# Last feed-forward part: split operands, weights moving 512 wide in up and down

### What is the reference?

```python
def conv_ffn(h, w_gate, w_up, dw_w, dw_b, w_down):
    g = causal_dwconv(h @ w_gate, dw_w, dw_b)        # 3 taps over positions
    return (jax.nn.silu(g) * (h @ w_up)) @ w_down    # D_FF = 2816

def reference(x, ...):
    for layer in range(DEPTH):                       # 2
        h = rms_norm(x, mix_norm_g[layer])
        x = x + (conv_attn_mixer(h, ...) if layer % 2 == 0 else gmlp_mixer(h, ...))
        h = rms_norm(x, ffn_norm_g[layer])
        x = x + conv_ffn(h, w_gate[layer], w_up[layer], ...)
    return x
```

### What does the change do?

The last part gets an order of its own. Gate stays as it was. Up works with the 128 own positions as stationary operand, split in `uh` and `ul`, and with the weights, split in `wh1` and `wl1`, moving 512 wide; its result has positions on the partitions, is scaled there by a column of roots, and is turned back by transposes. Down does the same with split hidden tiles and writes positions by features, on top of the residual, which matmuls against the identity put into PSUM. The output is stored as rows of positions. The two positions that the roll leaves over, those of the start of the sequence, are computed by core 7 in the two halo columns, for which earlier stages get small extra operations.

```diff
+SPLIT_AT = {2: (4, 5), 3: (6, 7)}
+for i in range(1, 5):
+    SPLIT_AT.update({4 * i: (8 * i, 8 * i + 1, 8 * i + 2), 4 * i + 1: (8 * i + 3, 8 * i + 4),
+                     4 * i + 2: (8 * i + 5, 8 * i + 6), 4 * i + 3: (8 * i + 7,)})
+POOL_LOW = (5, 7, 12, 15, 20, 23, 28, 31, 36, 39, 42)
+FIRST_SPLITS, LAST_SLOTS = 4, 4
...
+            sp.dma_start(liveB[:], live.partition_broadcast(P)).then_inc(live_in, 16)
...
-                sp.dma_start(ob[:, m0:m1, :], result[:, m0:m1, :]).then_inc(out_done, 16)
+                sp.dma_start(out[:, i * HALF:(i + 1) * HALF], result[:, i * HALF:(i + 1) * HALF]).then_inc(out_done, 16)
...
+            for i in POOL_LOW:
+                pool.tensor_tensor(wl1[i % LAST_SLOTS][:], ring[SLOT[pair]][:, half * 1024:(half + 1) * 1024],
+                                   wh1[i % LAST_SLOTS][:].bitcast(F32), ALU.subtract).then_inc(f_lop, 1)
...
+            def residual():
+                for m in range(KB):
+                    pe.matmul(bank(5 + m // 4, m % 4 * P, (m % 4 + 1) * P), x[:, m, 4:MIX], ident[:], start=m % 4 == 0, stop=False)
...
+            def last_up(j):
+                for t in range(group_size(j)):
+                    w = split_ready(("u", j, t // 2), t % 2)
+                    for kk in range(per):
+                        k, ks = per * t + kk, slice(kk * n, (kk + 1) * n)
+                        mm = passes(bank(up_bank(j), 0, n), (uh[:, k, :], ul[:, k, :]), (w[0][:, ks], w[1][:, ks]), k == 0, k == KB - 1)
+                    mm.then_inc(f_used, 1)
...
+                    mm = pe.transpose(bank(turned_bank(j), i * P, (i + 1) * P), ut[:, j % 2, i * P:(i + 1) * P], ident[:])
...
+            def last_down(b):
+                w = split_ready(("d", b // 2), b % 2)
+                pe.wait_ge(f_hidl, b + 1)
+                for half in range(2):
+                    ks = slice(half * HALF, (half + 1) * HALF)
+                    mm = passes(bank(5 + half), (hidh[:, b % 4, :], hidl[:, b % 4, :]), (w[0][:, ks], w[1][:, ks]), False, b == FB - 1)
+            for b in range(FB):
+                if up_at(b) is not None:
+                    last_up(up_at(b))
+                last_gate(b)
+                if up_at(b) is not None:
+                    last_turn(up_at(b))
+                if b >= LAG:
+                    last_down(b - LAG)
...
+            def last_split(i):
+                if i >= LAST_SLOTS:
+                    act.wait_ge(f_used, i - LAST_SLOTS + 1)
+                act.activation(wh1[i % LAST_SLOTS][:], ring[SLOT[pair]][:, half * 1024:(half + 1) * 1024], ACT.Copy).then_inc(f_hi, 1)
...
+            def gate_silu(b, n):
+                act.activation(tC[:, b % 2, 0:n - 2], tC[:, b % 2, 0:n - 2], ACT.Silu).then_inc(g_sile, 1)
+                act.activation(tC[:, b % 2, n - 2:n], tC[:, b % 2, n:n + 2], ACT.Silu).then_inc(g_silu, 1)
...
+            for b in range(FB):                 # ScalarE, last part
+                splits = list(SPLIT_AT.get(b, ()))
+                j = up_at(b)
+                if j:
+                    last_split(splits.pop(0)) if j < GROUPS - 1 else None
+                    if j < GROUPS - 1:
+                        last_split(splits.pop(0))
+                if j is not None:
+                    up_out_last(j)
+                gate_tap(FB + b, P)
+                if splits:
+                    last_split(splits.pop(0))
+                gate_silu(FB + b, P)
+                for i in splits:
+                    last_split(i)
+                if b == 1:
+                    hidden_high(0)
+                if b:
+                    hidden_high(b)
...
+            for b in range(FB):                 # VectorE, last part
+                splits = list(SPLIT_AT.get(b, ()))
+                j = up_at(b)
+                if j and j < GROUPS - 1:
+                    last_low(splits.pop(0))
+                    last_low(splits.pop(0))
+                gate_rows(FB + b, P, 2, (f_gate, b + 1))
+                gate_taps(FB + b, P)
+                for i in splits:
+                    last_low(i)
+                due.append(b)
+                if b:
+                    for d in due:
+                        hidden(d)
+                        hidden_low(d)
+                    due = []
```

More of the change, by code:

```diff
@@ L62, with group_size, up_at, low_count @@
 T_FFN1 = T_GO + 2 * KB
-NT = T_FFN1 + 3 * FB
-NPAIRS = NT // 2
+P_FFN1 = T_FFN1 // 2
+GROUPS, LAG = (FB + 3) // 4, 3
+def group_size(j):
+    return min(4, FB - 4 * j)
+def up_at(b):
+    return 0 if b == 1 else b // 4 if b and b % 4 == 0 else None
+LAST, SPLIT = [], []
+for b in range(FB + LAG):
+    if b < FB and up_at(b) is not None:
+        j = up_at(b)
+        LAST += [("u", j, i) for i in range(group_size(j) // 2)]
+        SPLIT += [(("u", j, t // 2), t % 2) for t in range(group_size(j))]
+    if b < FB and b % 2 == 0:
+        LAST.append(("g", b // 2))
+    if b >= LAG:
+        if (b - LAG) % 2 == 0:
+            LAST.append(("d", (b - LAG) // 2))
+        SPLIT.append((("d", (b - LAG) // 2), (b - LAG) % 2))
+LAST_PAIR = {what: P_FFN1 + i for i, what in enumerate(LAST)}
+NPAIRS = P_FFN1 + len(LAST)
+SPLIT_PAIR = [(LAST_PAIR[what], half) for what, half in SPLIT]
+SPLIT_OF = {key: i for i, key in enumerate(SPLIT)}
+SPLIT_AT = {2: (4, 5), 3: (6, 7)}
+for i in range(1, 5):
+    SPLIT_AT.update({4 * i: (8 * i, 8 * i + 1, 8 * i + 2), 4 * i + 1: (8 * i + 3, 8 * i + 4),
+                     4 * i + 2: (8 * i + 5, 8 * i + 6), 4 * i + 3: (8 * i + 7,)})
+SPLIT_AT.update({18: (37, 38), 19: (39,), 20: (40, 41), 21: (42, 43)})
+POOL_LOW = (5, 7, 12, 15, 20, 23, 28, 31, 36, 39, 42)
+FIRST_SPLITS, LAST_SLOTS = 4, 4
+def low_count(i):
+    return sum(1 for n in range(i + 1) if (n in POOL_LOW) == (i in POOL_LOW))
 EARLY = 3
@@ L95, in last_tile @@
 def last_tile(n):
[L96 to L100, removed]
+    i = n - T_FFN0 // 2
+    if 0 <= i < 3 * FB // 2:
+        b = 2 * (i // 3)
+        return ffn_tiles(T_FFN0, b + i % 3)[1] if i % 3 < 2 else ffn_tiles(T_FFN0, b + 1)[2]
     return 2 * n + 1
@@ L216, in program @@
         r_f = r_q
[L217 to L221, removed]
+        tG = at("tG", r_f, [P, 2, MIX + 2])
+        tC = at("tC", r_f + 8 * (MIX + 4), [P, 2, MIX])
+        tU = at("tU", r_f + 16 * (MIX + 4), [P, 2, OUT])
+        hid = at("hid", r_f + 24 * (MIX + 4), [P, 2, OUT])
+        hidl = at("hidl", r_f + 16 * (MIX + 4), [P, 4, P], F32R)
+        assert 4 * 4 * P <= 16 * (MIX + 4)
+        r_g = r_f + 32 * (MIX + 4)
         vm = at("vm", r_g, [P, GB, OUT])
@@ L237, in program @@
         assert r_le <= r_hb, (r_le, r_hb)
-        result = at("result", r_g, [P, KB, OUT])
+        hidf = at("hidf", r_le, [P, 2, P])
+        assert r_le + 8 * P <= r_hb, (r_le, r_hb)
+        r_split1 = (r_g, r_g + 8 * GB * OUT, r_g + 12 * GB * OUT, r_k)
+        wh1 = [at(f"wh1_{i}", o, [P, 1024], F32R) for i, o in enumerate(r_split1)]
+        wl1 = [at(f"wl1_{i}", o + 4096, [P, 1024], F32R) for i, o in enumerate(r_split1)]
+        uh = at("uh", r_g + 4 * GB * OUT, [P, KB, P], F32R)
+        ul = at("ul", r_g + 4 * GB * OUT + 4096, [P, KB, P], F32R)
+        result = at("result", r_g + 4 * GB * OUT, [P, D])
+        ut = at("ut", r_k + 8192, [P, 2, HALF])
         PAIR = 8192
@@ L314, in norm_cols, with up_bank, turned_bank, low_sem @@
             return (0, MIX) if n == 1 else (2, MIX)
+        def up_bank(j):
+            return 2 + j % 2
+        def turned_bank(j):
+            return (4, 7)[j % 2]
+        def low_sem(i):
+            return (f_lop if i in POOL_LOW else f_lo), low_count(i)
         def down_bank(m):
@@ L337, in load @@
                     before = max(i for i in range(n) if SLOT[i] == SLOT[n])
-                    if T_K // 2 <= before < T_OUT // 2:
+                    what = LAST[before - P_FFN1] if before >= P_FFN1 else None
+                    if what and what[0] == "g":
+                        sp.wait_ge(f_gate, 2 * what[1] + 2)
+                    elif what:
+                        for half in range(2):
+                            sp.wait_ge(*low_sem(SPLIT_OF[what, half]))
+                    elif T_K // 2 <= before < T_OUT // 2:
                         sp.wait_ge(w_lo, 2 * (before - T_K // 2) + 2)
@@ L372, in _ @@
                 load(n)
[L373 to L376, removed]
-                sp.dma_start(ob[:, m0:m1, :], result[:, m0:m1, :]).then_inc(out_done, 16)
-            sp.wait_ge(out_done, 48)
+            for i in range(2):
+                sp.wait_ge((res_done, res_done2)[i], 1)
+                sp.dma_start(out[:, i * HALF:(i + 1) * HALF], result[:, i * HALF:(i + 1) * HALF]).then_inc(out_done, 16)
+            sp.wait_ge(out_done, 32)
         @block.gpsimd
@@ L443, in _ @@
                     norm_sum(n, m)
+            for i in POOL_LOW:
+                pair, half = SPLIT_PAIR[i]
+                pool.wait_ge(f_hi, i + 1)
+                pool.tensor_tensor(wl1[i % LAST_SLOTS][:], ring[SLOT[pair]][:, half * 1024:(half + 1) * 1024],
```

(183 more changed lines are left out.)

89 lines of the change are left out of this document (65 added, 24 removed).

### Where does the old version spend its time?

The page is one execution under the profiler, slowest core; times in us unless marked ns, Lnnn a source line. Parts: engine busy times, 40 slices in busy tenths (PEclk is TensorE's granted clock), DMA queues, the critical chain, the costliest instruction groups (busy, mean ns, idle before and its releaser), DMA issues.

```text
span 493.7 us, 9105 instructions; the slowest of 8 cores (489.3 to 493.7 us)
## 1 busy us (share of the span) xinstructions
PE 470.9 (95%) x3842; PEld 452.6 (92%) x3842; DVE 194.2 (39%) x581; ACT 133.8 (27%) x279; POOL 34.2 (7%) x79
## 2 busy tenths in 40 slices
PE   4989999999998999999999999999999999999992
PEld 3989996767998999999999999999999999999991
DVE  3459866877123323223324223552113322332331
ACT  4358535543523111111113312212112111111110
POOL 4000000000017600000000200000110000000000
PEclk9999999999999999999999999999999999999997
DMA  8999323312499999999999999999996999900004
GB/s 228 333 336 310 125 85 97 96 29 85 130 306 334 327 333 334 327 339 331 332 340 332 336 338 340 333 334 333 303 313 191 285 293 301 287 15 1 1 0 43
DMA packets 19112, 117.69 MB, mean 238 GB/s; under 512 B 2176, under 2 KB 3456, under 8 KB 5888
## 3 DMA queue, kind: packets, MB, share of 16 engines
q1 hardware_dynamic: 18352, 115.48, 73.4%
q10 hardware_dynamic: 720, 1.64, 1.2%
HBM read 116.58 MB, written 0.53 MB: 237 GB/s over the span
## 4 chain that ended last, share of the span: by engine, by line
PE 86%; DVE 4%; DMA 4%; ACT 3%; issue 1%; DVEq 0%; SPq 0%
PE ps L457 44%; PE ps L715 16%; PE ps L462 11%; PE ps L807 6%; DMA ring<-wstream 4%; PE ps L677 3%; DVE acc L1077 1%; PE ps L550 1%; PE ps L662 1%; PE ps L573 1%; PE ps L772 1%; PE ps L584 1%; ACT L1004 1%; DVE wl L1038 0%; DVE hn L1203 0%
## 5 line engine op out<-in xcount | busy, mean ns | idle before, releaser
L457 PE MATMUL ps<-hn,ring 128*128 128x130 f32 (+1 forms) x1920 | 226.4, 276 | 1.5 <-issue 0.9
L457 PEld LDWEIGHTS ps<-hn,ring 128*128 128x128 f32 x1920 | 220.4, 191 | 2.4 <-issue 1.2
L715 PE MATMUL ps<-hid,ring 128*128 128x130 f32 x704 | 85.6, 275 | 1.5 <-DVE hid L1236 1.5
L715 PEld LDWEIGHTS ps<-hid,ring 128*128 128x128 f32 x704 | 81.9, 191 | 1.8 <-issue 1.8
L1008 ACT ACTIVATE tC<-tG,par 128x130 f32<-128x130 f32 x44 | 21.8, 495 | 148.6 <-DVE tG L1225 148.6
L1225 DVE TENSOR_TENSOR tG<-ps,rstdN 128x132 f32<-128x132 f32 (+1 forms) x44 | 13.0, 295 | 120.5 <-PE ps L457 115.8
L1077 DVE SCALAR_TENSOR_TENSOR acc<-a,par,acc 128x132 f32<-128x132 f32 x120 | 33.7, 350 | 0.3 <-ACT acc L849 0.3
L807 PE MATMUL ps<-u,ring 128*128 128x130 f32 x256 | 28.8, 275 | 0.0
L807 PEld LDWEIGHTS ps<-u,ring 128*128 128x128 f32 x256 | 28.7, 190 | 0.0
L457 PE MATMUL ps<-hf,ring 128*128 128x162 f32 (+1 forms) x128 | 20.5, 325 | 7.3 <-DMA ring<-wstream 7.3
L457 PEld LDWEIGHTS ps<-hf,ring 128*128 128x128 f32 x128 | 19.8, 214 | 7.5 <-DMA ring<-wstream 7.5
(11 more groups left out here) (174 smaller groups left out, 424.8 us busy)
## 6 DMA issues: line engine op xcount, KB each, us to landing
ring<-wstream SPq DMA_DIRECT2D x101, 1024.0 KB, 21.6
xr<-xo SPq DMA_DIRECT2D x4, 608.0 KB, 16.1
bm<-bias ACTq DMA_DIRECT2D x5, 320.0 KB, 3.2
ring<-wstream SPq DMA_DIRECT2D x2, 512.0 KB, 7.8
ringk<-wstream SPq DMA_DIRECT2D x1, 1024.0 KB, 17.1
ringv<-wstream SPq DMA_DIRECT2D x1, 1024.0 KB, 20.7
bm<-bias SPq DMA_DIRECT2D x3, 320.0 KB, 20.1
wspr<-wsp SPq DMA_DIRECT2D x1, 512.0 KB, 4.3
```

The source lines that it names most:

```text
L457: mm = pe.matmul(out, weights(n, half, k), src[:, k, c0:c1], start=k == 0, stop=k == KB - 1)
L715: mm = pe.matmul(down_bank(m), weights(pair, b % 2, m), hid[:, b % 2, :], start=b == 0 and m % 3 == 0, stop=last)
```

### How fast was the old version?

| what | value |
|---|---|
| time, median of 3 runs | 492.82 us (492.72 to 492.95) |
| profiled execution: its own time, its span | 495.41 us, 493.7 us |
| granted clock, all cores | 0.994 to 0.998 of full speed |
| busy in the span: PE, DVE, ACT, POOL | 95%, 39%, 27%, 7% |
| chain that ended last: PE, DVE, DMA, ACT | 86%, 4%, 4%, 3% |
| L1225 DVE, gate rows out of PSUM | 295 ns each |
| L1008 ACT, last tap | 495 ns each |
| L1227 and L1229 DVE, other taps | 355 and 359 ns each |
| L1010 ACT, SiLU | 312 ns each |

### What was expected?

TensorE was taken to bound the last feed-forward part. From 492.8 us, less 14.5 (TensorE) and 4.5 (end), plus 1 (small operations) and 4 (stalls), came 478.8 us; most likely 478.5 us, range 472 to 486.

### What happened to the run time?

Run time went up by 4.0%.

The changed kernel takes 512.75 us (511.67 us the fastest) against 492.88 us before, a ratio of 1.040, interval 1.037 to 1.043: 4% slower. The profiled execution of the kernel before was 2.5 us above its median, so differences between profiled executions are smaller than between medians.

A forecast was written before the change was run, and what follows sets the result against it.

The forecast's parts named there:

- TensorE's own work: Last feed-forward part: up and down's 78.8 us become 60 us of passes plus 4.3 us transposes and residual, saving about 14.5 us.
- The end: Last store: 130 KB in 520-byte pieces took 8.7 us, 320 KB in long rows 3.2 us; 4.5 us saved.
- Small operations ahead: Small operations in front of the layer norm and the first feed-forward part, adding about 1 us.
- The stalls: Last part: about 3.4 us of work per engine against TensorE's 4.6 us a block, hand-overs making tiles late, 4 us in all.
- strongest way to slower: Last part: chain of splits, taps, SiLU, hidden split takes 6 us a block, not 5.4, adding 13 us, about 502; slower 0.04.

### Why was the prediction wrong?

The prediction was 478.5 us with 472 to 486, faster with a chance of 0.94; measured were 512.75 us, 4% slower. The main cause: the low halves of the split weights (the weight less its high half), which VectorE and GpSimd make, reach TensorE late. With the low halves of the weights left out after the first four, and everything else in place, the kernel took 480.9 us, a ratio of 0.972 to the kernel before, where the changed one has 1.040.

**TensorE's own work: right.** The prediction replaced 78.8 us of up and down by 60 us of passes and 4.3 us of transposes and residual, a saving of 14.5 us. With no weight splits beyond the first four the last part took 105.4 us against 119.3 us before, 13.9 us less, with TensorE busy throughout. The low clock isn't the price of these passes: in that run the clock stayed full through the whole part on all eight cores. Two small sums were a little off, without weight for the forecast: the row prices give 4.2 us and not 4.3 for transposes and residual, and with them TensorE's work is 4.7 us a block and not 4.6.

**The end: right in kind, a little small.** Predicted were 4.5 us for storing 2 KB rows instead of 520-byte ones, from a load of 320 KB as the nearest row. From the last matmul to the end of the span it went from 8.6 us to 3.1 us in the mean of the eight cores, 5.5 us less, with the last store landing in 2.1 us instead of 5.2 to 9.0.

**Small operations ahead: about right.** Predicted was 1 us. The last part starts 0.7 us later in the mean of the eight cores (0.7 us earlier on core 5, 2.0 us later on core 0).

**The stalls: the step that failed.** The prediction gave each supplying engine "about 3.4 us of work in a block for which TensorE needs 4.6 us", and so put all stalls at "4 us in all". Against the run without weight splits, the last part of the changed kernel is 29.8 us longer on core 5 (135.2 against 105.4) and 34.9 us on core 0. Three things were left out of the step.

1. *An average over unlike blocks.* TensorE doesn't need 4.6 us in each block; it needs 3.2 us in three of four and about 9.2 us in the one with the up group. VectorE and ScalarE take their work of a block in a fixed order, with a wait for each other at each hand-over. From gate rows to gate rows VectorE took 3.9, 5.6 and 5.1 us for the three short blocks. They fall behind there, and can't catch up in the long one, since their next operation needs a gate that TensorE does behind the up group. A group of four blocks then takes 23.8 us, where TensorE's work is 18.7 us (measured without weight splits) and the kernel before took 21.4 us. VectorE has about 14.3 us of work of its own in it (six subtracts of 1.25 us and four blocks of 1.7 us), or 3.6 us a block, near the 3.4 predicted. Even with the 3.0 us for which GpSimd holds it, it isn't full, so the group is limited by the order and the hand-overs and not by load alone. Making every split two places earlier, with six buffers, took TensorE's waits for weights from 22.5 to 2.5 us on core 5 and put 12.9 us of waits for ScalarE's copy of the up group in their place. That kernel took 503.3 us, ratio 1.019.

2. *GpSimd's subtracts were never priced.* They take 2.37 us against VectorE's 1.25, and hold VectorE: its subtract of the hidden block, 0.29 us alone, takes 1.5 or 2.0 us when it starts during one, twice in each group. Leaving out these eleven alone gave a ratio of 1.004 and a group of 21.5 us; leaving out VectorE's alone gave 1.018 and a group of 21.9 us at the full clock. Moving GpSimd's eleven to VectorE still gave 1.026, as VectorE then has two more in every group. The Trainium skill, page "SBUF — State Buffer", section "SBUF: two separate sides", says that VectorE and GpSimd have a port pair in common that one of them holds for a whole instruction, and that a VectorE operation with two SBUF inputs has to wait for a GpSimd operation that reads SBUF. The trace agrees: `hidl`, the subtract of the hidden block, with two SBUF inputs, ends 0.15 us after GpSimd's subtract, and `hidf`, the multiply ahead of it with one input in PSUM, keeps its 0.29 us inside one.

3. *The clock.* TensorE's clock falls to 1.2 GHz now and then after its waits: behind a wait of 3.19 us the passes of core 0 start 0.42 us apart instead of 0.23. Core 0 has 20.0 us of the last part at the low level, core 5 has 6.8 us, and core 0 is 5.1 us longer in this part. By that rate, 0.39 us for each us more at the low level, the low clock makes up about 8 us of core 0's part, an estimate. The Trainium skill, page "TensorE: Matmul & The Clock Gate", section "Part 1: The HAM clock gate", says that the clock is gated by how busy TensorE was. The traces agree in the main: without waits for low halves the clock was full through the part on all eight cores, and with them it fell on most cores. That a given wait lowers the clock isn't shown. Core 5 has one of 3.15 us, after which its passes keep 0.23 us, and with GpSimd's subtracts alone left out two of the eight cores kept the full clock through the part in spite of 12 us of waits.

For core 0 this gives 105.4 + 22.4 of waits for low halves + about 8 for the clock, 136 of 140.3 us. The other 4 to 5 us were not followed up.

The prediction's strongest way to slower, a chain of 6 us a block on the other engines and 502 us, was the true mechanism and nearly the true size: 23.8 us a group is 5.95 us a block. It got a chance of 0.04 since the sum of busy times was taken for the length of the chain, though the prediction had named the hand-overs. It still fell 10.7 us short. The clock, which it didn't have, would make up about 8 us of this by the estimate above.

What stays open: how the loss divides between GpSimd's latency and its hold on VectorE. No run separated them. Nor was an order tried in which VectorE has work during the up group, so it isn't shown that such an order would reach the 480 us.

### What carries over to other kernels?

When work moves from TensorE to a supply chain on other engines, lay out one whole period of the schedule, with the hand-overs and the order of every engine, and compare it block by block, since a mean of busy time hides that a fast stretch starves and a slow one can't be used to catch up. Price each engine that is given work by itself, and what it holds up elsewhere. A wait on TensorE may cost more than its length, as the clock may fall behind it.

### What did the runs show of the hardware?

- A VectorE subtract of two SBUF tiles, 128x128 float32, took 0.29 us alone and 1.5 to 2.4 us when it started during a GpSimd subtract of 128x1024, and ended 0.15 us after it. A subtract of 128x1024 that started during one took 2.23 us instead of 1.23. A VectorE multiply with one input in PSUM was not held (0.29 us).
- A float32r pass of 512 columns started every 0.23 us at the full clock and every 0.42 us at the low one.
- The same program had between 6.8 and 20.0 us at the low clock in the last part of its eight cores, and spans from 502.3 to 509.2 us with it.
- A store of 256 KB in 2 KB rows landed in 2.1 us; one of 130 KB in 520-byte pieces, issued behind two of 195 KB, in 5.2 to 9.0 us over the eight cores.
